# The first conditioning group in four column slices, and three gate-layer units computed tile by tile behind it

## The edit

The 2048 columns are read as four slices of 256 shift and the same 256 scale columns, each slice in two halves of four feature tiles (1 MB, by two transfers). A slice holds all that two feature tiles of the activations need. The columns of a slice are 1 KB long in memory where a row block had 8 KB. The slices have eight places of their own and no ring.

```diff
+            def slice_load(x):
+                s, r = divmod(x, 2)
+                src = d["w_ada"].rearrange("(k p) (h c) -> p k h c", p=P, h=9)
+                for half in range(2):
+                    e.dma_start(ada0[x][:, :, half, :], src[:, 4 * r:4 * r + 4, half, 2 * P * s:2 * P * s + 2 * P]
+                                ).then_inc(ada_first_in[x], 16)
...
-            for k in range(ADA_RING):
-                e.dma_start(ada0[:, k, :], ada_rows(0, k)).then_inc(ada_first_in[k], 16)
-            for k in range(ADA_RING, KD):
-                e.wait_ge(ada_used, k - ADA_RING + 1)
-                e.dma_start(ada0[:, k % ADA_RING, :], ada_rows(0, k)).then_inc(ada_first_in[k], 16)
+            slice_load(0)
+            slice_load(1)
             for u in range(2 * KF):
                 load(U_GU1 + u, d["w_gu1"][u])
+                if u == 2:
+                    for x in range(2, 2 * SLICES):
+                        slice_load(x)
```

```diff
+            def slice_step(x):
+                s, r = divmod(x, 2)
+                e.wait_ge(ada_first_in[x], 32)
+                if r == 0 and s >= 2:
+                    e.wait_ge(ada_copied, s - 1)
+                for q in range(4):
+                    ins = mm(PS[32 * q:32 * q + 32, 7 - s % 2, :], csil[:, 4 * r + q, :],
+                             ada0[x][:, q, :, :].rearrange("p h c -> p (h c)"), start=(r == 0), stop=(r == 1),
+                             skip_group_check=True)
+                ins.then_inc(ada_used, 1)
+            def slice_turn(s):
+                e.wait_ge(part_copied, s + 1)
+                for t in range(4):
+                    ins = mm(PS[:, 7 - s % 2, NMOD * t:NMOD * t + NMOD], part[:, P * t:P * t + P], pick[:, :],
+                             start=True, stop=True)
+                ins.then_inc(ada_turned, 1)
+            def first_tile(u, slot, k):
+                wh_, wl_ = split_of(0, u), split_of(1, u)
+                e.wait_ge(u_lo, k + 1)
+                if k == 0:
+                    e.wait_ge(lo_ready, u + 1)
+                    if slot == RINV_SLOT[0]:
+                        e.wait_ge(nt_ready, 8)
+                for w, x in ((wh_, x_hi), (wh_, x_lo), (wl_, x_hi)):
+                    for a in range(2):
+                        ins = mm(out2(slot)[:, a, :], w[:, k, :], x(k, a),
+                                 start=(k == 0 and w is wh_ and x is x_hi), stop=(k == KD - 1 and w is wl_))
...
             def gate_units(ug, og):
-                e.wait_ge(nt_ready, 8)
-                two_units(ug)
-                unit(ug + 2, 2, x_hi, x_lo, 0, True, True)
+                for s in range(SLICES):
+                    if s < SLICES - 1:
+                        slice_step(2 * s + 2)
+                        for v in range(3):
+                            first_tile(ug + v, v, 2 * s)
+                        slice_step(2 * s + 3)
+                        slice_turn(s + 1)
+                        for v in range(3):
+                            first_tile(ug + v, v, 2 * s + 1)
+                for k in (KD - 2, KD - 1):
+                    for v in range(2):
+                        first_tile(ug + v, v, k)
+                for k in (KD - 2, KD - 1):
+                    first_tile(ug + 2, 2, k)
                 e.wait_ge(psum_free, og + 2)
                 unit(ug + 3, 1, x_hi, x_lo, 0, True, True)
...
-            for k in range(KD):
-                if k == 2:
-                    norm_sum(0)
-                elif k == 4:
-                    norm_spread(0)
-                ada_step(k)
-            ada_turn(0)
+            norm_sum(0)
+            norm_spread(0)
+            e.wait_ge(csil_ready, 1)
+            slice_step(0)
+            slice_step(1)
+            e.wait_ge(pick_made, 1)
+            slice_turn(0)
```

VectorE does the eight scaled tiles, the slices' copies and modulation columns, the splits and the sums of token tiles for the Strassen passes in this order, and then goes on with the gate units:

```diff
+            def first_norm():
+                inv_root(0)
...
+                lo(2)
+                keep_slice(1)
+                slice_mods(1)
+                x_low(2)
+                x_low(3)
+                token_sum(0)
+                token_lo(0)
+                keep_slice(2)
+                slice_mods(2)
+                x_low(4)
+                x_low(5)
+                for x in range(1, 4):
+                    token_sum(x)
+                for x in range(1, 4):
+                    token_lo(x)
+                keep_slice(3)
+                slice_mods(3)
+                x_low(6)
+                x_low(7)
...
-                token_sum("T1")
-                token_sum("T2")
-                lo_second(ug + 2)
+                lo(ug + 3)
+                for x in range(4, 7):
+                    token_sum(x)
+                weight_sum(ug, 0, S1)
+                weight_sum(ug, 0, S2)
                 e.wait_ge(bias_out, 16)
                 e.wait_ge(silu_ready, 1)
                 e.wait_ge(unit_used, ug + 2)
                 e.tensor_tensor(halves(hx[:, 0, :]), halves(sg[:, 0, :]), out2(1), ALU.mult).then_inc(psum_free, 2)
-                lo(ug + 3)
-                weight_sum(ug, 0, S1)
-                token_sum("T4")
-                weight_sum(ug, 0, S2)
-                token_sum("T3")
```

More of the change, by code:

```diff
@@ L326, in build @@
         h_tail = at("h_tail", o_tail, [P, 2, T], F32R)
-        ada0 = at("ada0", 0, [P, ADA_RING, 4 * 512])
+        piece_at = [o_S, SET, o_ada, 2 * SET, 5 * SET, 6 * SET, o_hx + 4 * T * 4, o_ada + 4 * 512 * 4]
+        ada0 = [at(f"ada0_{x}", o, [P, 4, 2, 2 * P]) for x, o in enumerate(piece_at)]
+        early = [[at(f"early{u}_{x}", o + x * 8 * P * 4, [P, 8, P], F32R) for x in range(2)]
+                 for u, o in zip(OWN_SPLIT, (o_hx + 8 * T * 4, o_ada))]
         oneh = at("oneh", o_first, [33, LF])
@@ L564, in wait_used, with split_of, columns_of @@
                 e.wait_ge(st_used, sum(x != S4 for _, x in done))
+        def split_of(which, u):
+            if u in OWN_SPLIT:
+                return early[OWN_SPLIT.index(u)][which]
+            return (wh, wl)[which][:, u % SPLITS]
+        def columns_of(t, s, a=0, b=2):
+            return t[:, 0:2 * KD].rearrange("p (h k) c -> p h k c", h=2)[:, a:b, 2 * s:2 * s + 2, :]
         def unit_k(u):
@@ L610, in build @@
         consts_in, vec_in, cond_in, bias_in = sem("consts_in"), sem("vec_in"), sem("cond_in"), sem("bias_in")
-        x_in = [sem(f"x_in{i}") for i in range(2)]
+        x_in = [sem(f"x_in{i}") for i in range(4)]
+        cst_in, pick_made, ones_made = sem("cst_in"), sem("pick_made"), sem("ones_made")
         ada_first_in = [sem(f"ada_first_in{k}") for k in range(KD)]
@@ L633, in build @@
         w1_first_in = bias_in
-        land_in = [sem(f"land_in{i}") for i in range(8)] + ada_first_in + x_in + [cond_in]
+        land_in = [sem(f"land_in{i}") for i in range(8)] + ada_first_in + x_in[0:2] + [cond_in]
         l_hi, l_lo, l_used = sem("l_hi"), sem("l_lo"), sem("l_used")
@@ L761, in _, with sum_squares @@
             e.memset(vec[:, V_LAST:V_PAD], 0.0).then_inc(pad_zero, 1)
-            e.memset(ones[:, :], 1.0)
-            def sum_squares(n):
+            e.memset(ones[:, :], 1.0).then_inc(ones_made, 1)
+            def sum_squares():
                 e.memset(ssq[:, :], 0.0).then_inc(ssq_ready, 1)
[L767 to L773, removed]
+                for k in range(KD - 1):
+                    e.wait_ge(h_ready, k + 1)
+                    e.wait_ge(ssq_ready, 1 + k)
                     e.tensor_tensor(sq[:, :], h[:, k, :], h[:, k, :], ALU.mult).then_inc(sq_ready, 1)
-                    e.wait_ge(sq_ready, 4 * n + 1 + k)
+                    e.wait_ge(sq_ready, 1 + k)
                     e.tensor_tensor(ssq[:, :], ssq[:, :], sq[:, :], ALU.add).then_inc(ssq_ready, 1)
@@ new lines, in first_norm @@
+            def first_norm():
+                for k in range(KD):
+                    e.wait_ge(x_in[k // 2], 16)
+                    e.activation(normed(0, k), h[:, k, :], ACT.Square).then_inc(x_sq, 1)
+                e.wait_ge(ms_ready, 1)
+                e.activation(root5[:, 0:5], root5[:, 0:5], ACT.Sqrt).then_inc(root_ready, 1)
+                split(0)
+                split(1)
+                for s in range(SLICES):
+                    e.wait_ge(mods_ready, s + 1)
+                    modulate(0, 2 * s)
+                    modulate(0, 2 * s + 1)
+                    rounded_first(2 * s)
+                    rounded_first(2 * s + 1)
+                    if s == 0:
+                        split(2)
+                    elif s == 1:
+                        token_hi(0)
+                    elif s == 2:
+                        for x in range(1, 4):
+                            token_hi(x)
@@ L1039, in gate_units @@
                 hidden_hi(21)
[L1042 to L1046, removed]
+            first_norm()
             gate_units(U_GU1, U_DN1)
@@ new lines, in token_sum @@
+            def token_sum(x):
+                name, a, b = MADE[x]
+                t = hx[:, KF - KD:KF, :].rearrange("p k (a t) -> p k a t", a=2)
```

(70 more changed lines are left out.)

291 lines of the change are left out of this document (123 added, 168 removed).

## What the kernel has to compute

```python
def rms_norm(x, g):
    y = xf * lax.rsqrt(jnp.mean(xf * xf, axis=-1, keepdims=True) + EPS)
    return y * g
def modulate(x, g, shift, scale):
    return rms_norm(x, g) * (1 + scale[:, None, :]) + shift[:, None, :]
def swiglu(u, w_gu, w_down):
    gate, val = jnp.split(u @ w_gu, 2, axis=-1)
    return (jax.nn.silu(gate) * val) @ w_down

mod = (jax.nn.silu(c) @ lw['w_ada'] + lw['b_ada']).reshape(B, N_SUB, 3, D_MODEL)
h = x + 0.5 * mod[:, 0, 2][:, None] * swiglu(modulate(x, gn[0], mod[:, 0, 0], mod[:, 0, 1]),
                                             lw['w_ffn1_gu'], lw['w_ffn1_down'])
...
```

## Baseline

| | before |
|---|---|
| time, median of 3 runs | 715.81 us (714.28 to 725.09) |
| the profiled execution: its time | 718.8 us |
| its span, slowest core (3) | 717.0 us |
| spans of the cores | 706.9 to 717.0 us |
| TensorE busy | 670.4 us (94%) |
| VectorE busy | 542.2 us (76%) |
| ScalarE busy | 359.0 us (50%) |
| GpSimd busy | 95.9 us (13%) |
| DMA | 146.26 MB, mean 204 GB/s |

### Its profile

One profiled execution on the slowest core, in us unless ns is written; L12 is line 12 of the kernel. 1 busy time (PEld: TensorE's weight loads), 2 busy tenths in 40 slices (PEclk: granted clock), 3 DMA queues, 4 the chain that ended last, 5 costly groups with the idle time before them and its releaser, 6 DMA issues.

```text
span 717.0 us, 12104 instructions; the slowest of 8 cores (706.9 to 717.0 us)
## 1 busy us (share of the span) xinstructions
PE 670.4 (94%) x4731; PEld 552.4 (77%) x4731; DVE 542.2 (76%) x868; ACT 359.0 (50%) x594; POOL 95.9 (13%) x104
## 2 busy tenths in 40 slices
PE   3859999999999999999999998899799999899996
PEld 0339988888899999999999997897446665566654
DVE  2446987777788999768688798256888669899985
ACT  2056555554455665621121218033567866787772
POOL 4243000000000000022112224616032000000000
PEclk9959999999999999999999998999799999899998
DMA  8963377877523333476767508248979999999990
GB/s 259 333 215 112 92 250 243 265 254 249 176 86 93 118 118 104 112 227 199 246 198 246 180 24 278 74 122 211 299 198 158 210 250 317 341 315 332 336 304 17
DMA packets 39072, 146.26 MB, mean 204 GB/s; under 512 B 5343, under 2 KB 5983, under 8 KB 35416
## 3 DMA queue, kind: packets, MB, share of 16 engines
q1 hardware_dynamic: 36592, 140.07, 63.3%
q0 software_dynamic: 1904, 4.89, 2.9%
q10 hardware_dynamic: 520, 0.53, 0.3%
HBM read 144.93 MB, written 1.07 MB: 204 GB/s over the span
## 4 chain that ended last, share of the span: by engine, by line
PE 79%; DVE 7%; DMA 6%; issue 3%; ACT 3%; SPq 0%; POOL 0%; DVEq 0%; ACTq 0%
PE PS L1980 28%; PE PS L1931 16%; PE PS L2217 7%; PE PS L2218 7%; PE PS L2219 6%; PE PS L2073 5%; DMA ada<-in_w_ada 4%; PE PS L1880 3%; PE PS L2107 1%; DMA raw<-in_w_dn 1%; DMA w<-in_w 1%; DVE raw_lo L1304 1%; DVE raw_l_lo L1304 1%; PE PS L2323 1%; PE PS L2307 1%
## 5 line engine op out<-in xcount | busy, mean ns | idle before, releaser
L1980 PE MATMUL PS<-X,wh 128*128 128x258 f32 x1120 | 204.6, 284 | 0.2 <-DVE wl L1370 0.2
L1980 PEld LDWEIGHTS PS<-X,wh 128*128 128x128 f32 x1120 | 173.2, 189 | 12.9 <-issue 7.9
L1980 PE MATMUL PS<-X,wl 128*128 128x258 f32 x560 | 158.2, 283 | 0.0
L1980 PEld LDWEIGHTS PS<-X,wl 128*128 128x128 f32 x560 | 105.7, 189 | 0.0
L894 ACT ACTIVATE wh<-raw 128x640 fp32r<-128x640 f32 (+2 forms) x34 | 27.7, 815 | 110.9 <-PE PS L1931 90.4
L1931 PE MATMUL PS<-hl,wh 128*128 128x258 f32 x352 | 71.1, 283 | 0.0
L959 ACT ACTIVATE wh<-S 128x512 fp32r<-128x512 f32 x80 | 50.3, 628 | 31.9 <-DVE S L1388 19.7
L1370 DVE TENSOR_TENSOR wl<-S,wh 128x512 fp32r<-128x512 f32 x80 | 55.0, 688 | 13.2 <-ACT wh L959 12.6
L774 POOL TENSOR_TENSOR sq<-h 128x516 f32<-128x516 f32 x11 | 15.0, 1364 | 342.2 <-DVE h L1364 332.4
L1931 PEld LDWEIGHTS PS<-hl,wh 128*128 128x128 f32 x352 | 54.6, 190 | 0.0
L1286 DVE TENSOR_TENSOR wl<-raw,wh 128x768 fp32r<-128x768 f32 (+2 forms) x35 | 32.8, 939 | 28.1 <-ACT wh L894 28.0
(11 more groups left out here) (554 smaller groups left out, 1476.2 us busy)
## 6 DMA issues: line engine op xcount, KB each, us to landing
ada<-in_w_ada SPq DMA_DIRECT2D x24, 1024.0 KB, 8.0
raw<-in_w_gu SPq DMA_DIRECT2D x44, 512.0 KB, 5.4
raw_l<-in_w_late SPq DMA_DIRECT2D x32, 512.0 KB, 10.9
raw<-in_w_late SPq DMA_DIRECT2D x31, 512.0 KB
ada_l<-in_w_ada SPq DMA_DIRECT2D x24, 512.0 KB, 5.1
raw_e<-in_w_late SPq DMA_DIRECT2D x16, 512.0 KB, 12.5
raw_h<-in_w_late SPq DMA_DIRECT2D x14, 512.0 KB, 10.6
raw_b<-in_w_late SPq DMA_DIRECT2D x14, 512.0 KB, 11.0
```

The costliest lines, as they stand in the source:

```text
L1980: ins = mm(triple(i, PASS_BANK[j]), w[:, k, :], X[:, s, which, k, :], start=(j in (A11, A12, S1) and k == 0 and w is wh_ and which == 0), ...
```

## Forecast, written ahead of the run

Bound by the first conditioning group, then TensorE. Last slice near 46 us, low part near 54 us, fourth unit near 60 us instead of 68.2 us: 8 us gained, carried to the end, giving 708 us, range 701 to 715 us.

## Measured

New time over old: 1.0067, so slower.

The changed kernel takes 722.95 us (median of 20 runs) against 718.84 us for the kernel before (20 runs). The ratio is 1.0067, with a 95% interval of 1.0042 to 1.0091: slower by 0.7%, or 4.8 us (0.0067 of 718.84 us). The forecast was 708 us, faster by about 8 us. (On core 3 the fourth unit ends at 81.0 us, against 80.2 us in the mean of the cores, so most of core 3's excess lies behind the stretches read here.)

The account below looks back on a forecast made before the run.

Parts of the forecast that it names:

- The last slice lands near 46 us: Slice loading: 3 us for unit weights put ahead, 3 to 4 us for 1 KB pieces, so the last lands near 46 us.
- From the landing to the last low part, 7 to 8 us, ready near 54 us: Last slice's step, copy, turn, modulation, rounding and low parts: 7 to 8 us after landing, done near 54 us.
- Most of the 17 us of gate tiles move ahead of the last slice: TensorE: most of the 17 us for three units moves in front of the last slice.
- Half clock: TensorE between slices: half clock, counted only in the slower case, where the fourth unit starts 2 us later than before.
- the rival: Slices: 1 KB pieces cost 50% more, last lands near 55 us, TensorE at half clock: 718 us; no separate chance given.
- 5.5 us from the last low part to the fourth unit: VectorE: split, three sums, two weight sums ahead of the slot-freeing product, about 5.5 us; fourth unit starts near 60 us.
- What is gained at the fourth unit carries to the end: Behind the fourth unit, VectorE and TensorE are full; the 8 us gained is carried to the end.
- The other side: Strongest slower case: slices need 37 us instead of about 25 us, fourth unit 2 us later: 718 us; no separate chance.

## Review

### Why the prediction was wrong

The main cause of the slowdown is the order in which each slice has to pass through the engines' queues, together with a wait for PSUM that the change laid open; the later landing of the slices, which looks like the culprit, is not. (A slice's trip is its two steps, the copy out of PSUM, the turn, the modulation columns, the modulation, the rounding and the low parts.) With the two removed together (both steps of the next slice and its turn ahead of the tiles that cover them, and PSUM banks of its own for the fourth unit) the cores' mean span is the 710.1 us of the kernel before (within 2.6 us), where the changed kernel has 717.9 us. With slices 1 to 3 not read at all it stays at 717.6 us, as with them. Taken one at a time against the changed kernel, the order moved the end of the fourth gate-layer unit (behind which both kernels do the same) from 80.8 to 76.9 us, the slot from 80.8 to 76.3 us, both to 73.1 us, and before the change it was 73.8 us.

Two limits of this. The gain by the order isn't the order alone, since the clock changed with it: from 25 to 65 us the granted clock, the mean of the eight cores, was 0.82 before and 0.83 in the changed kernel, but 0.89 with the turns ahead. On the cores with 0.83 to 0.84 in both orders (seven with the turns ahead, eight without) the last low part was ready at 64.1 us against 65.2 us; so about 1 us of the 3.5 us stands at an equal clock, and no run separates the rest. And the two causes account for the loss against the kernel before, not for the 8 us of gain that were forecast and didn't come: with both removed the fourth unit still starts at 67.2 us, where 60 us were forecast. On the two cores where the clock was back early (0.96 and 0.91 from 25 to 65 us) it ended at 70.2 and 69.6 us and on the other six at 73.6 to 75.2 us, so the half clock has a part there; how the rest divides stays open.

Point by point:

- **The last slice lands near 46 us.** It landed later: its last packet begins at 50.5 us, against 38.6 us for the last row before. The 1.5 MB of unit weights ahead of it were put at 3 us; their 384 packets of 4096 bytes, at 206 ns in the mean on 16 engines, are 4.9 us. The price of the short pieces was right: a packet of 1024 bytes takes 55.0 ns in the mean, one of 8192 bytes 388.6 ns before the change, or 48.6 ns a KB, so 8192 short packets on 16 engines take about 3.3 us more, where the estimate was 3 to 4 us. "DMA: Bandwidth & Descriptors" of the Trainium skill, section Specifications, puts the smallest transfer for line rate at 512 bytes. By that rule alone the pieces would have cost nothing; the traces show 13% more for each byte, and the measurement decides. The miss in the landing cost nothing in this order of the queues: without the reads of slices 1 to 3 the fourth unit ended at 81.0 us, as with them. Whether it would hold the kernel once both causes are removed was not tested.
- **From the landing to the last low part, 7 to 8 us, ready near 54 us.** This is the step that failed. The trip itself took 7.6 us (58.8 to 66.4 us), as forecast (from the last step to the first gate tile it was 8.3 us before, 39.75 to 48.05 us, a little more than was read), but it was taken to start when the slice lands. It started 8.3 us later, and the last low part was ready at 66.4 us. TensorE works its queue in order: the steps of slice 3 stand behind the tiles and the turn of slice 2, and those behind slice 2's own trip through VectorE and ScalarE. I counted one trip, of the last slice; there are four, each behind the one ahead of it. The run with all steps and turns ahead of the units shows it plainest: slice 3's steps were done by 52.6 us and VectorE copied their result at 56.7 us, behind its work for slice 2. With slices 1 to 3 not read and the turns ahead the last trip still ended near 61 us.
- **Most of the 17 us of gate tiles move ahead of the last slice.** 108 of the 144 matmuls did, 12.7 us at 0.118 us each, and they gave about 5 us: with the units behind all slices the kernel was slower by another 5 us, some 2.5 us of it by the lower clock in which its units then ran. But on core 3 the steps and turns of slices 1 to 3 take 12.5 us of TensorE (8.5 and 4.0 us) in the same queue. Before, all steps but the last (1.9 us) ran beside the landing of the rows. The sum had a term only for the last step and turn, 2.1 us of the 12.5 us.
- **Half clock.** It was priced only in the rival. On core 5 of the changed kernel the clock is back at 1.00 at 35 to 45 us and the fourth unit ends at 78.6 us; on core 0 it is at 0.50 until 50 us and the unit ends at 84.6 us. In the two profiled executions of the changed kernel four of the sixteen cores have a clock of 0.79 from 25 to 65 us, and their fourth units end at 83.0 to 84.6 us; the others have 0.83 to 0.87, and end at 77.5 to 81.5 us. Stretches of the changed kernel on core 0 and then on core 5 (length, busy us of PE, PEld, DVE, ACT, POOL with instructions, granted clock, DMA share, GB/s):

```profile
35.00:40.00 5.00, 3.08 (x12) 2.81 (x13) 4.57 (x6) 1.09 (x2) 0.00 (x0) 0.50 1.02 299
40.00:45.00 5.00, 4.19 (x19) 2.23 (x19) 0.69 (x1) 0.00 (x0) 0.00 (x0) 0.50 0.99 296
45.00:50.00 5.00, 5.00 (x23) 4.83 (x23) 1.77 (x5) 2.56 (x4) 0.67 (x2) 0.50 0.99 264
...
35.00:40.00 5.00, 3.95 (x31) 2.73 (x30) 1.69 (x3) 0.00 (x0) 0.00 (x0) 1.00 0.98 281
40.00:45.00 5.00, 4.98 (x41) 3.94 (x40) 2.67 (x5) 2.72 (x5) 0.66 (x2) 1.00 0.97 268
```

  At the low level (1.2 GHz) a stretch of 5 us with a busy TensorE holds 19 to 23 matmuls, at the high one (2.4 GHz) 41. With TensorE's waits ahead of the first tiles filled the fourth unit ended 1.4 to 2.0 us sooner. The kernel before has as low a clock in this stretch (0.82), so the loss against it is not made by more half clock; but the clock sets a good part of where each core ends, and its whole price in the new order wasn't measured. "TensorE: Matmul & The Clock Gate" of the Trainium skill, section "What's actually happening", says that the throttled state is the default and that activity releases it. The trace agrees: on core 3 the granted clock falls in the sparse stretch of slices at 30 us (0.66 in 30 to 35 us), and again behind the wait for the slot (0.70 in 75 to 80 us).
- **5.5 us from the last low part to the fourth unit.** It took 7.0 us (66.4 to 73.4 us). VectorE's work was right (4.9 us, to 71.3 us, and then 0.7 us for the product), but not ScalarE's table load of 1.28 us in front of the first SiLU, which holds the product until 72.7 us. Before, it lay under the third unit, which began at 62.6 us (core 3 of the kernel before):

```profile
63.78 1.28 ACT L990 ACT_TABLE_LOAD   x1
```

  The change moves the third unit's tiles in front, so only 1.6 us of matmuls (68.81 us on) stand between the end of the pair and the fourth unit, and TensorE idles for 3.0 us; behind that the clock falls on six of the eight cores. With a slot of its own the unit ended 4.5 us sooner.
- **What is gained at the fourth unit carries to the end.** This held in all eight kernels: against the kernel before, the cores' mean span moved by what the end of the fourth unit moved by, within 1 us, from -0.7 to +11.3 us.
- **The other side.** The rival gave 718 us by pieces 50% dearer and a half clock. It had the direction right by the wrong price: the pieces were 13% dearer for each byte, the landing did not hold the path, and the time (722.95 us) was beyond it.

### What to carry to other kernels

Cutting an input into slices multiplies the trip that each slice makes through in-order queues. Before counting the work that moves forward, write down for every slice where its step, copy, turn and modulation stand in each queue, behind what, and add the steps that no longer hide under the transfer. Look also at what the moved work used to cover: here the third unit covered a table load and a product, and its removal cost about as much as the order did (4.5 and 3.9 us). Look at the granted clock of every variant, too: an edit of the order can move it, and then the gain isn't the order's alone. A cheap test of whether a transfer is to blame is to leave it out.

### What the runs showed of the hardware that was not expected

- 1024-byte packets took 55.0 ns in the mean (changed kernel, core 3) and the 8192-byte ones that they replace 388.6 ns (before, core 3): 13% more for each byte, at 250 to 350 GB/s a core.
- A wait of 3.0 us of TensorE cost more than 4 us: the unit behind it took 7.3 us instead of 6.0 us in the mean of eight cores (7.55 us and 5.93 us where one stretch of half clock fell into it, and where none did).
- The same stretch of the same kernel ended up to 7 us apart on the eight cores (77.5 to 84.6 us), latest on the cores whose clock from 25 to 65 us was lowest (0.79: 83.5 and 84.6 us; 0.83 to 0.87: 77.5 to 81.0 us).
- On the second chip the mean clock of a core over the span was mostly either near 0.97 or near 0.93 (at times lower, down to 0.80), in pairs of cores (0 and 1, 2 and 3, and so on) and changing from run to run; the span of a core in the kernel before was 726.4 us in the mean at the low one and 710.1 us at the other.
